# Two token blocks taking turns on each unit of gate and up weights, in a two-block transformer kernel on one core

### What does this kernel compute?

```python
def swiglu(x, w_gu, w_down):          # x: 256 x 1024, hidden width 2816
    g, u = jnp.split(x @ w_gu, 2, axis=-1)
    return (jax.nn.silu(g) * u) @ w_down

for l in range(DEPTH):                # first block; the second has the same shape
    f = swiglu(rms_norm(x, ffn1_pre_g[l]), ffn1_w_gu[l], ffn1_w_down[l])
    x = x + 0.5 * rms_norm(f, ffn1_post_g[l])
    m = hybrid_mixer(rms_norm(x, mix_pre_g[l]), ...)
    x = x + rms_norm(m, mix_post_g[l])
    f = swiglu(rms_norm(x, ffn2_pre_g[l]), ffn2_w_gu[l], ffn2_w_down[l])
    x = x + 0.5 * rms_norm(f, ffn2_post_g[l])
```

### What does the change do?

In chunks 1 to 9 of each FFN TensorE now goes through the four units, and on each unit both token blocks take their turn. On ScalarE the two silus of a chunk, and on VectorE its two products, now follow each other directly, behind all four gate and up splits.

```diff
@@ tensor_program
     def steady(f):
         for j in range(1, LAST):
-            for t in range(2):
-                units(f, j, t, 0, 4)
+            for q in range(4):
+                for t in range(2):
+                    gate_up(f, j, t, q)
             for t in range(2):
                 down(f, j - 1, t, 0)
                 down(f, j - 1, t, 1)
@@ scalar_program
             both_high(f, j - 1)
-            split(1 if j > 1 else 2)
+            split(3 if j > 1 else 4)
             silu(f, j, 0)
-            split(2)
             silu(f, j, 1)
             split(2)
```

### What did one profiled run look like?

How to read it: one execution, slowest core, us unless ns; L and a number is a source line. 1 busy time by engine, 2 the same in 40 slices (tenths; PEclk the granted TensorE clock), 3 DMA queues, 4 the chain that set the end, 5 groups by cost and what they waited for, 6 DMA issues and landing times.

```text
span 1882.0 us, 25018 instructions
## 1 busy us (share of the span) xinstructions
PE 1873.4 (100%) x8974; PEld 1572.4 (84%) x8974; DVE 1574.0 (84%) x3072; ACT 1103.4 (59%) x1812; POOL 153.5 (8%) x193
## 2 busy tenths in 40 slices
PE   9999999999999999999999999999999999999999
PEld 7888998888888898888888888888888888888887
DVE  7998789988898868998799878689879987858986
ACT  6554876555655586655555557555555555656553
POOL 1120030000000013000000014100000000500000
PEclk9999999999999999999999999999999999999999
DMA  6765535665666553665466645356655664535653
GB/s 247 238 220 180 197 128 188 217 199 168 199 229 213 168 191 124 201 205 198 160 214 213 204 144 186 113 182 201 201 165 192 212 202 152 180 113 193 206 193 111
DMA packets 97787, 350.25 MB, mean 186 GB/s; under 512 B 10880, under 2 KB 12032, under 8 KB 97408
## 3 DMA queue, kind: packets, MB, share of 16 engines
q1 hardware_dynamic: 95184, 340.13, 54.6%
q10 hardware_dynamic: 2448, 8.53, 1.3%
q0 software_dynamic: 32, 0.00, 0.0%
HBM read 347.57 MB, written 1.05 MB: 185 GB/s over the span
## 4 chain that ended last, share of the span: by engine, by line
PE 94%; DVE 3%; ACT 1%; issue 1%; DMA 0%; SPq 0%; POOL 0%; DVEq 0%; ACTq 0%
PE ps_gu L482 18%; PE ps_gu L480 18%; PE ps_gu L481 18%; PE ps_acc L480 10%; PE ps_acc L482 10%; PE ps_acc L481 10%; PE ps_gu L726 1%; PE ps_gu L727 1%; PE ps_gu L728 1%; PE ps_acc L500 1%; DVE sb_wl L1932 1%; PE ps_gu L1074 0%; DMA sb_scratch<-stream 0%; PE ps_acc L1035 0%; PE ps_tr L480 0%
## 5 line engine op out<-in xcount | busy, mean ns | idle before, releaser
L480 PE MATMUL ps_gu<-sb_wh,sb_xh 128*128 128x512 f32 (+2 forms) x1592 | 620.4, 390 | 0.3 <-DVE sb_wl L1929 0.3
L482 PE MATMUL ps_gu<-sb_wh,sb_xl 128*128 128x512 f32 (+2 forms) x1592 | 617.2, 388 | 0.0
L481 PE MATMUL ps_gu<-sb_wl,sb_xh 128*128 128x512 f32 (+2 forms) x1592 | 616.7, 387 | 0.0
L1257 ACT ACTIVATE sb_wh<-sb_raw,sb_const 128x512 fp32r<-128x512 f32 x344 | 248.2, 721 | 274.6 <-DMA sb_raw<-stream 130.2
L1994 DVE STREAM_TRANSPOSE sb_scratch<-sb_scratch 32x128 f32<-32x128 f32 x1280 | 387.4, 303 | 24.8
L1932 DVE TENSOR_TENSOR sb_wl<-sb_raw,sb_wh 128x1024 fp32r<-128x1024 f32 (+2 forms) x296 | 352.5, 1223 | 23.2 <-ACT sb_wh L1261 20.7
L482 PEld LDWEIGHTS ps_gu<-sb_wh,sb_xl 128*128 128x128 f32 x1592 | 298.9, 188 | 60.0
L480 PEld LDWEIGHTS ps_gu<-sb_wh,sb_xh 128*128 128x128 f32 x1592 | 299.0, 188 | 59.7 <-issue 1.3
L481 PEld LDWEIGHTS ps_gu<-sb_wl,sb_xh 128*128 128x128 f32 x1592 | 299.1, 188 | 58.6
L1261 ACT ACTIVATE sb_wh<-sb_raw 128x1024 fp32r<-128x1024 f32 (+2 forms) x296 | 302.4, 1044 | 64.7 <-DMA sb_raw<-stream 29.6
L1927 DVE SCALAR_TENSOR_TENSOR sb_wl<-sb_raw,sb_const,sb_wh 128x512 fp32r<-128x512 f32 x344 | 257.6, 749 | 90.4 <-ACT sb_wh L1258 90.1
(11 more groups left out here) (279 smaller groups left out, 1580.2 us busy)
## 6 DMA issues: line engine op xcount, KB each, us to landing
sb_raw<-stream SPq DMA_DIRECT2D x620, 512.0 KB, 4.4
sb_raw<-stream SPq DMA_DIRECT2D x8, 416.0 KB, 4.1
sb_raw<-stream SPq DMA_DIRECT2D x8, 390.0 KB, 3.7
sb_scratch<-stream SPq DMA_DIRECT2D x6, 512.0 KB, 8.6
sb_gpost<-post_gains ACTq DMA_DIRECT2D x6, 512.0 KB, 5.2
sb_params<-params ACTq DMA_DIRECT2D x2, 1128.5 KB, 7.7
sb_scratch<-gain_rows ACTq DMA_DIRECT2D x4, 512.0 KB, 5.9
sb_raw<-stream SPq DMA_DIRECT2D x4, 384.0 KB, 3.1
```

What stands on the lines that cost most here:

```text
L480: pe.matmul(out, xh, wh, start=start, stop=False)
L481: pe.matmul(out, xh, wl, start=False, stop=False)
L482: return pe.matmul(out, xl, wh, start=False, stop=stop)
L1257: go(m.wh[:, u % RING, 0:512], m.unit(u)[:, 0:512], ACT.Copy, scale=m.gpre[:, e, k:k + 1])
```

### How long did it take before?

| what | value |
|---|---|
| median of three runs | 1882.58 us (1882.54 to 1883.8) |
| the profiled execution's own time | 1883.3 us |
| its span, first to last instruction | 1882.0 us |
| TensorE busy | 1873.4 us |
| VectorE, ScalarE, GpSimd busy | 1574.0, 1103.4, 153.5 us |
| bytes moved | 350.25 MB, mean 186 GB/s |
| mean granted TensorE clock | 1.000 |

### What happened to the run time?

The kernel needs nearly the same time, 0.26% more.

The changed kernel takes 1887.99 us (median of 8 runs, 1887.34 to 1888.73), the kernel before 1882.74 (8 runs): 5.25 us more, a ratio of 1.0026 with a 95% interval of 1.0018 to 1.0035. The forecast was 1886.6. The profiled execution spans 1887.1 us against 1882.0.

The account below looks back on a forecast made before the run. TensorE was taken as the bound, busy 1873.4 of 1882.0 us. Delays of 1.40 us in the first FFN and 2.57 in the second to eighth summed to 3.97, giving 1886.6 us against the median 1882.58; range 1884.0 to 1889.4.

Parts of the forecast that it names:

- Steady chunks are bound by TensorE and cannot change: Steady chunks of each FFN: TensorE busy throughout, 16.32 us a chunk, so reordering wins almost nothing there.
- Alternating accumulators is free: Gate and up matmuls: changing accumulator every six costs nothing, as the down phase already does at 0.2267 us a matmul.
- The rival of a falling clock: TensorE: alternating accumulators makes it pause and drop to its lower clock level, 1970 us; chance 1%.
- First wait: Six matmuls into chunk 1, gu1 waits for hidden(0, 1): 1.96, 0.63, 0.23, 0.64, 0.23 us in FFN 1 to 5.
- Second wait: Start of chunk 2, TensorE needs hidden(1, 0), now behind all splits: 0.58, 0.80, 0.41, 0.33 us in FFN 2, 4, 5, 6.
- The two delays of an FFN don't add: Chunks 1 and 2: first delay pushes out the second's due time, the larger counts; 2.57 us for FFN 2 to 8.
- Refill of 0.13 after each wait: TensorE after a wait: 0.13 us to refill the pipe, besides 0.06 from releaser's end to matmul.
- Later chunks and handovers as before: After chunk 2: VectorE's chain some 0.40 us a chunk longer, nothing counted; every FFN hands over as today, later by its delay.
- Mostly hidden: Rival at chunk 1: splits come forward by the product's 0.40 us, +2.3 us, 1884.9 us; chance 21%.
- slower further: Rival at chunks 2 and 3: the longer VectorE chain stays behind TensorE, 1889.0 us; chance 19%.
- Slots freed sooner: Faster rival: ring slots free 4.1 us sooner, seven handovers each start 0.6 us sooner, 1878.4 us; chance 4%.
- the bound of 0.73: First FFN: any gain is bounded by the 0.45 + 0.13 + 0.15 us TensorE loses at its two waits.

Follow-up runs that it names:

- the second execution: The unmodified changed kernel profiled once more, against the kernel before: 1887.40 us in one run, beside 1882.14.
- the third: The unmodified changed kernel profiled a third time, against the kernel before: 1889.72 us in one run, beside 1882.14.

### Why was the prediction right, and which term was too small?

- **Steady chunks are bound by TensorE and cannot change.** Right: 16.32 us a chunk and granted clock 1.00 after, and chunks 2 or 3 to 9 in the new order cost nothing.
- **Alternating accumulators is free.** Right: the phase of 48 matmuls is 10.88 us in either order. The rival of a falling clock is out: the granted clock stayed at 1.000. The oscillation that the Trainium skill tells of in a kernel that cycled through accumulator banks (TensorE: Matmul & The Clock Gate, "A second HAM failure mode: psum-queue depth-cycling") does not show in this kernel.
- **First wait, six matmuls into chunk 1.** Right in place and size: 3.24 us forecast, 3.35 to 3.40 in three executions, and 3.1 between the two runs with five buffers.
- **Second wait, at the start of chunk 2, set by unit 13's transfer.** Right in place and cause, by the pair with five buffers. Its size is the term that failed: 0.73 us forecast on top of the first waits, 2.44 in the profiled execution, 0.84 and 3.53 in two others. The step took the landing times of one execution as fixed. They are not, and the new order passes a late one to TensorE whole, where the old one had hidden(1, 0) off that path (with chunk 1 in the old order, a transfer that took 5.63 us cost the seventh FFN 0.26). Most of the error is the seventh FFN, 0.12 forecast and 1.57 or 1.70 measured; small waits in FFN 2 and 3, put at nothing, add some 0.2 each there, next to nothing in the second execution and 0.58 and 0.41 in the third.
- **The two delays of an FFN don't add.** Right: 5.5 us for the second alone and some 3.1 for the first would be 8.6, and both together cost 5.25.
- **Refill of 0.13 after each wait.** Right: the first matmul after each takes 0.50, and where only the refill was lost, in chunk 2, it was 0.13 to 0.17. The Trainium skill's rule on weight loads pulled ahead (TensorE: Matmul & The Clock Gate, Part 2, step 1) would have taken 1.0 from the sum. The trace shows no such pull across a wait: the load for the matmul at 301.46 begins at 301.45.
- **Later chunks and handovers as before.** Right for the whole change: no handover moved by more than 0.04 us in the profiled execution; in the second execution one moved by 0.47. That this needs both halves I did not see: the run with TensorE's order alone went 9 us past my expectation, since I had followed silu 0 and not the splits behind it.
- **Rivals.** Mostly hidden (1884.9) and slower further (1889.0) bracket the result; no wait came at chunk 3, so the slower mechanism as I put it is out. Slots freed sooner brought nothing; the 4.2 us that this rival puts on the handovers also lie outside the bound of 0.73 that the prediction gives for a gain.

### What carries over to other kernels?

When a bound engine's work is reordered without being changed, list for each semaphore how much sooner it is needed and how much later it is given, and look at the first repetitions of a loop, where the slack is thinnest. An instruction in a strict queue costs what stands behind it: move the producers with the consumer, or a late operand holds up unrelated work. Slack in one trace has to cover the spread of transfer times as well as their mean.

### What did the runs show of the hardware?

A semaphore wait on TensorE costs 0.06 us from the end of the releaser to the matmul and 0.13 to 0.17 more in the matmuls after it, 0.15 even where the releaser ended 0.05 us ahead of the due time (kernel before, at 48.66). A 512 KB transfer issued at the same moment of the program took 4.0 to 4.7 us to land in seven traces and 5.6 to 6.0 us in five. The opening of the program, before the first matmul into gu0, varied between 14.59 and 17.27 us among the profiled executions, more than most effects looked for here.
